# Down products on four tiles of 264 tokens instead of three of 352 in three of four feed-forward groups

**Profile.** How to read it: one execution, slowest core, us unless ns; L and a number is a source line. 1 busy time by engine, 2 the same in 40 slices (tenths; PEclk the granted TensorE clock), 3 DMA queues, 4 the chain that set the end, 5 groups by cost and what they waited for, 6 DMA issues and landing times.

```text
span 2996.1 us, 42960 instructions
## 1 busy us (share of the span) xinstructions
PE 2842.8 (95%) x16139; PEld 2451.7 (82%) x16174; DVE 1623.4 (54%) x2788; ACT 994.1 (33%) x1272; POOL 647.3 (22%) x280
## 2 busy tenths in 40 slices
PE   5999989999999999999999989899999999999997
PEld 2778733379999999999987976234999999999997
DVE  7757677785452534524544767763435345344355
ACT  4246746533221211111233565563332111121112
POOL 1411410011222231222242034000112212222121
PEclk9999999999999999999999999999999999999999
DMA  5412100142222222212241311002122222222222
GB/s 219 137 65 85 37 22 1 59 161 84 84 84 70 84 70 84 82 59 84 77 137 48 121 43 37 1 1 64 43 71 84 68 73 81 74 84 72 82 81 89
DMA packets 71352, 224.95 MB, mean 75 GB/s; under 512 B 17232, under 2 KB 17488, under 8 KB 70096
## 3 DMA queue, kind: packets, MB, share of 16 engines
q1 hardware_dynamic: 70192, 219.36, 21.6%
q10 hardware_dynamic: 1056, 4.19, 0.3%
HBM read 211.44 MB, written 11.54 MB: 74 GB/s over the span
## 4 chain that ended last, share of the span: by engine, by line
PE 43%; issue 32%; DVE 10%; ACT 7%; POOL 4%; DVEq 2%; DMA 1%; ACTq 0%; POOLq 0%; SPq 0%
PE ps L990 34%; ACT notsel L779 5%; POOL w_lo L617 4%; PE ps L1248 2%; DVE smax L1734 1%; PE ps L1232 1%; PE ps L1041 1%; DVE hf L1400 1%; DMA w_ada<-in_w_ada 1%; PE ps L1104 1%; PE ps L1216 1%; DVE s_cand L1530 1%; PE ps L1236 1%; DVE s_keep L1542 1%; PE ps L1238 1%
## 5 line engine op out<-in xcount | busy, mean ns | idle before, releaser
L617 POOL TENSOR_TENSOR w_lo<-w_raw,w_hi 128x1024 fp32r<-128x1024 f32 x202 | 498.9, 2470 | 1852.9 <-ACT w_hi L730 1852.9
L990 PE MATMUL ps<-u_hi,w_hi 128*128 128x352 f32 (+1 forms) x2112 | 457.5, 325 | 2.1 <-ACT rstd L934 2.1
L990 PE MATMUL ps<-u_hi,w_lo 128*128 128x352 f32 (+1 forms) x2112 | 458.4, 325 | 0.0
L990 PE MATMUL ps<-u_lo,w_hi 128*128 128x352 f32 (+1 forms) x2112 | 455.6, 324 | 0.0
L730 ACT CAST w_hi<-w_raw 128x1024 fp32r<-128x1024 f32 x202 | 211.0, 1045 | 531.0 <-PE ps L990 315.5
L990 PEld LDWEIGHTS ps<-u_hi,w_hi 128*128 128x128 f32 x2112 | 362.1, 189 | 3.7 <-ACT rstd L934 2.7
L990 PEld LDWEIGHTS ps<-u_lo,w_hi 128*128 128x128 f32 x2112 | 361.0, 189 | 0.0
L990 PEld LDWEIGHTS ps<-u_hi,w_lo 128*128 128x128 f32 x2112 | 360.9, 189 | 0.0
L779 ACT ACTIVATE notsel<-score,s_cand 128x384 bf16<-128x384 f32 (+3 forms) x248 | 297.7, 1202 | 144.9 <-DVE s_cand L1530 144.7
L1832 DVE SCALAR_TENSOR_TENSOR x<-ps,mod,x 128x704 f32 (+3 forms) x240 | 125.4, 578 | 348.9 <-PE ps L990 342.8
L990 PE MATMUL ps<-a_hi,w_hi 128*128 128x352 f32 x1056 | 228.7, 325 | 4.3 <-POOL w_lo L617 2.2
(11 more groups left out here) (270 smaller groups left out, 4121.2 us busy)
## 6 DMA issues: line engine op xcount, KB each, us to landing
w_ada<-in_w_ada SPq DMA_DIRECT2D x96, 512.0 KB, 4.7
w_raw<-in_w_up SPq DMA_DIRECT2D x88, 512.0 KB, 3.4
w_raw<-in_w_in SPq DMA_DIRECT2D x34, 512.0 KB, 3.5
cw<-in_convw SPq DMA_DIRECT2D x32, 512.0 KB, 4.9
ada_later<-in_w_ada SPq DMA_DIRECT2D x24, 512.0 KB, 3.7
w_raw<-in_w_down SPq DMA_DIRECT2D x32, 384.0 KB, 3.1
w_raw<-in_w_down SPq DMA_DIRECT2D x32, 320.0 KB, 2.9
w_raw<-in_w_out SPq DMA_DIRECT2D x16, 512.0 KB, 3.5
```

Source lines behind the costliest of these rows:

```text
L617: nc.gpsimd.tensor_tensor(w_lo[slot][:], w_raw[:], w_hi[slot][:].bitcast(F32), ALU.subtract)\
L990: last = nc.tensor.matmul(ps[:, bank + t, 0:w], wt[slot][:, kk, :], mv[:, kk, t * TW:t * TW + w], start=(at == 0 and p == 0), stop=(at == ...
```

**Old kernel.**

| what | before |
|---|---|
| time, median of 3 runs | 3000.29 us (2999.56 to 3002.55) |
| span of the profiled execution (its own time is not given beside it) | 2996.1 us |
| mean granted TensorE clock | 0.987 |
| PE (TensorE matmul) busy | 2842.8 us, 95% |
| PEld (weight load) busy | 2451.7 us, 82% |
| DVE (VectorE) busy | 1623.4 us, 54% |
| ACT (ScalarE) busy | 994.1 us, 33% |
| POOL (GpSimd) busy | 647.3 us, 22% |

**Task.**

```python
h2 = rmsnorm(x, g_norm2[l]) * (1.0 + sc2) + sh2
x = x + ga2 * ((jax.nn.silu(h2 @ w_gate[l]) * (h2 @ w_up[l])) @ w_down[l])   # D_FF = 2816
```

**Modification.** The function for a strip takes the number of token tiles as an argument. In the first three groups of each layer the down strips use four tiles of 264 tokens, in banks 0 to 3 and 4 to 7 in turn; TensorE waits before them for `up_scaled` of the group's last block. VectorE's addition of a result is cut to fit: 792 prompt tokens out of three banks, then 232 prompt tokens and 32 sample tokens out of the fourth. The last group is as before.

```diff
--- before.py
+++ after.py
@@ -972,7 +972,7 @@
                     last = nc.tensor.matmul(ps[:, 5, 0:DEC], ones, of[:, SEQ:TOK], start=(n == 0), stop=(n == len(parts) - 1))
                 last.then_inc(rms_summed.sem, 1)
 
-            def strip(l, j, slot, bank, nk, hi, lo, k_ready=None, beside=None, more=0, steps=None):
+            def strip(l, j, slot, bank, nk, hi, lo, k_ready=None, beside=None, more=0, steps=None, tiles=NT):
 
                 pe.wait_ge(w_ready.sem, w_ready.at(l, j + 1))
                 steps = steps or [(kk, (0, 1, 2), kk + 1) for kk in range(nk)]
@@ -985,10 +985,11 @@
                             pe.wait_ge(k_ready[0].sem, k_ready[0].at(l, k_ready[1] + ready))
                     for p in products:
                         wt, mv = ((w_hi, hi), (w_hi, lo), (w_lo, hi))[p]
-                        for t in range(NT):
-                            w = TW + more if t == NT - 1 else TW
+                        for t in range(tiles):
+                            tw = TOK // tiles
+                            w = tw + more if t == tiles - 1 else tw
                             last = nc.tensor.matmul(ps[:, bank + t, 0:w], wt[slot][:, kk, :],
-                                                    mv[:, kk, t * TW:t * TW + w],
+                                                    mv[:, kk, t * tw:t * tw + w],
                                                     start=(at == 0 and p == 0), stop=(at == len(steps) - 1 and p == products[-1]))
                     if at == len(steps) - 1:
                         last.then_inc(w_used.sem, 1)
@@ -1359,12 +1360,15 @@
                                 pe.wait_ge(x_fed.sem, x_fed.at(l, KD * g - 1 + e))
                             pe.wait_ge(taken.sem, taken.at(l, f + G_BLOCK[g]))
                             strip(l, f * 2 + (G_STRIP[g] + e), e, 3 * e, KD, u_hi, u_lo, None, None, 2)
+                    wide = g < len(GROUPS) - 1
+                    if wide:
+                        pe.wait_ge(up_scaled.sem, up_scaled.at(l, G_BLOCK[g] + nf))
                     with pe.Fori(0, KD // 2) as d:
                         for e in range(2):
 
                             pe.wait_ge(x_fed.sem, x_fed.at(l, d * 2 + (KD * g + e - 1)))
-                            strip(l, d * 2 + (G_STRIP[g] + 2 * nf + e), e, 3 * e, nf, a_hi, a_lo,
-                                  (a_ready, G_BLOCK[g]) if e == 0 else None)
+                            strip(l, d * 2 + (G_STRIP[g] + 2 * nf + e), e, (4 if wide else 3) * e, nf, a_hi, a_lo,
+                                  (a_ready, G_BLOCK[g]) if e == 0 else None, tiles=4 if wide else NT)
             keep_warm(WARM_SUM, 7)
             rms(DEPTH, 0)
 
@@ -1822,6 +1826,17 @@
                 if l == 0:
                     modulation(l, 1, 2, 5)
                 mixed_lo(M_LOW[2:])
+
+                def add_fed(d, bank):
+
+                    w = TOK // 4
+                    for c, dst, src in (
+                            (0, x[:, d, 0:3 * w].rearrange("p (a b) -> p a b", a=3), ps[:, bank:bank + 3, 0:w]),
+                            (0, x[:, d, 3 * w:SEQ], ps[:, bank + 3, 0:SEQ - 3 * w]),
+                            (1, x[:, d, SEQ:TOK], ps[:, bank + 3, SEQ - 3 * w:w])):
+                        last = nc.vector.scalar_tensor_tensor(out=dst, in0=src, scalar=mod[:, 5, d, c:c + 1],
+                                                              in1=dst, op0=ALU.mult, op1=ALU.add)
+                    last.then_inc(x_fed.sem, 1)
 
                 def add_gated(which, d, bank, done):
 
@@ -1890,7 +1905,10 @@
                     with dve.Fori(0, KD // 2 - (1 if last_group else 0)) as d:
                         for e in range(2):
                             dve.wait_ge(w_used.sem, w_used.at(l, d * 2 + (G_STRIP[g] + 2 * nf + e + 1)))
-                            add_gated(5, d * 2 + e, 3 * e, x_fed)
+                            if last_group:
+                                add_gated(5, d * 2 + e, 3 * e, x_fed)
+                            else:
+                                add_fed(d * 2 + e, 4 * e)
                             if last_group:
                                 add_square(sq_ready.at(l, d * 2 + (KD + e + 1)), e)
                     if last_group:
```

**Outcome.** Run time stayed within half a per cent, up by 0.36%.

| | time, us | runs |
|---|---|---|
| before | 3000.79 (2999.56 to 3002.55) | 4 |
| after | 3012.53 (3010.05 to 3015.49) | 4 |
| ratio, as recorded | 1.0036, 95% interval 1.0024 to 1.0048 | |

A forecast was written before the change was run, and what follows sets the result against it. TensorE was taken to bound the feed-forward stage. From 3000.3 us, +15 for the finer cut, +9.6 for the added wait and -2 for shrunken addition waits gave 3023 us, range 3010 to 3034.

The forecast's parts named there:

- the change is slower, through the wait: Before the down strips TensorE stands about 1.6 us at six group ends: +9.6 us; chance of slower 0.93.
- each matmul costs a fixed 18 ns whatever its width: In the down strips, four 264-column matmuls take 502 ns, 18.5 ns more a step; over 816 steps +15 us.
- the 0.41 ns a column of bf16 matmuls: Slope from bf16 matmuls of 384 and 128 columns, taken for the down strips: 143 ns of 161.3 for 352 columns.
- a floor from the weight load does not bind at 264 columns: In the down strips the weight load sets no limit, since matmuls of only 34 columns take 118 ns each.
- 2 us of waits come back, those for the additions: TensorE's later start shrinks its waits for VectorE's additions, 2.1 us in all: about -2 us.
- a step of 428 ns: Rival: in the down strips the 18 ns vanish at 264 columns, 56 ns less a step, about 2962 us; faster 0.03.
- at about 3009 us: Rival: in the down strips the excess merely scales with the columns, so only the stalls stay; no separate chance given.

**Why the prediction was right in part and wrong in part.**

The main cause of the measured outcome is the added wait of TensorE for VectorE's scaling of the last up product. With the wait alone, three tiles as before, the kernel took 3013.69 us, ratio 1.0046 (1.0032 to 1.0059); with four tiles of 264 in banks that need no such wait it took 3000.63 us, ratio 0.9999 (0.9990 to 1.0008). The change as a whole took 3012.53 us, against 3000.79 before.

**That the change is slower, through the wait.** Right. TensorE was foreseen to stand about 1.6 us at six group ends, 9.6 us; the trace shows six waits of up to 1.8 us, 10.8 us together. With the restart, the time from the gate matmul behind the sums for the normalisation to the first down matmul grew from 131.77 to 133.71 us in the first group, 1.94 us; six times that is 11.6 us.

**That each matmul costs a fixed 18 ns whatever its width, so that the fourth tile adds 15 us.** Wrong, and this is the step that failed. It took the 0.41 ns a column of bf16 matmuls for these fp32r ones and called the rest of 161.3 ns a price per matmul. The traces show 161.8 ns for 352 columns before and 121.0 ns for 264 after, which is 0.46 ns a column in both and no rest: a step of four takes 484 ns, a step of three 485 ns. The bf16 slope was right for bf16 (matmuls of 512 columns start 216 ns apart in the trace before, 0.42 ns a column), but not for these. The term was worth -0.23 us in a group of six blocks, not +2.7 us, and with the four tiles and no wait the kernel took 3000.63 us, where +15 us would have stood. The page "TensorE: Matmul & The Clock Gate" of the Trainium skill, section "Back-to-back issue gap", gives for the isolated gap between warm matmuls, without the budget of weight loads, the columns over 2.4 GHz plus 2.5 ns; by that the fourth matmul would add some 2 us in all (an estimate from that page). The trace agrees that the constant is small, and for bf16 also with the size (216 ns for 512 columns), but not for these matmuls: 161.8 ns were measured for 352 columns, where the page's formula gives 149.

**That a floor from the weight load does not bind at 264 columns.** Right, with little room: cut into 352, 352, 176 and 176 the kernel took 3048.85 us, and a 176-column matmul with its weight load cost 111 ns on average; in these strips two weight loads never started less than 108 ns apart.

**That 2 us of waits come back, those for the additions.** Right in size by luck, wrong in place. Those waits are still there (2.1 us) and belong to the last group. What came back is the first wait for a weight strip's low part in the five-block group, 0.55 us in the trace before and gone after; that group went from 58.90 to 58.00 us, once a layer, 1.8 us in all. With the wait alone it took 57.95 us, with the cut alone 58.92.

**What was not in the sum.** After a wait the granted clock is sometimes 0.50, or 1.2 GHz, at the beginning of the down strips, which cost 1.6 us in the profiled execution (71.28 us instead of 69.68 for one group). With 11.6 us for the waits and 1.6 for the clock, less 1.8 in the groups of five blocks, 0.9 in the four groups of six (0.23 each, by the cut) and 0.5 in the two last groups, the sum is 10.0 us; the two feed-forward stages of the traces did grow by 10.0 us. Why the last groups were 0.25 us shorter stays open: they were so with the wait alone and with the cut alone too, and their code is unchanged. The other 2.2 us between the two traces (spans of 2996.1 and 3008.3 us) lie outside these stages, mainly between them, where the kernels do the same work: 683.84 us before and 686.53 after, at a mean clock of 0.98 and 0.97. So the median of 11.7 us is not split by the traces: that more waits than one were followed by the low clock in the other executions is likely but not shown.

That 3012.53 us lies within 3010 to 3034 is luck. Without the 15 us the prediction's own terms give 3008 us, below its range; that the waits cost 2 us more than was put, and that the low clock came on top, carried it just inside.

The way to a faster kernel that the prediction named, a step of 428 ns, had the right doubt, that the 18 ns might not be paid per matmul, but drew the wrong end from it: the excess is paid by the column, and a finer cut neither saves nor loses it. The prediction did name that case too, at about 3009 us, and for the cut it is the one that came.

**What to carry to other kernels.**

When a change moves results to other PSUM banks, look at who still reads those banks when the first matmul wants to start. A bank plan that shares none with the last product made the same cut free (3000.63 against 3012.53 us). Take the price per column from matmuls of the same type as yours; here a slope from bf16 left a rest of 18 ns that looked like a price per matmul. And add to a wait of TensorE what the clock may do after it.

**What was not expected of the hardware.**

- A matmul in this kernel's 32-bit form costs 0.46 ns a column at a granted clock of 1.00 (161.8 ns for 352, 121.0 for 264), with no measurable constant between these two. At 2.4 GHz that is 1.1 cycles. Its weight load sets a floor: in the down strips the starts of two were never less than 108 ns apart, and 176-column matmuls cost 111 ns on average instead of 81.
- Standing for 1.8 us was followed, within 1.5 us of the restart, by a granted clock of 0.50 in 4 of 12 waits (one of six in the changed kernel, three of six with the wait alone); in the down groups of the kernel before and of the two with four tiles and no wait there was none. The Trainium skill, page "TensorE: Matmul & The Clock Gate", section "What's actually happening", says that the low clock is the default and that activity releases the full one; the trace with the wait alone agrees so far: after the stand it shows 13 matmuls in 3.2 us at 0.50, and with TensorE busy in the next 3.2 us 22 at 1.00. What decides after which wait it falls stays open.
